# Conditioning matmuls with the condition vectors standing, four contraction chunks in the array's column quarters

## The chip, the cores and the metric

One core of a Trainium2 chip runs the whole kernel in one launch. The metric is the device time in microseconds (us); the kernel before was run three times. TensorE is PE in the profile (PEld its weight loads), VectorE DVE, ScalarE ACT, GpSimd POOL and SyncE SP.

## The reference, cut to what matters

One decoder layer for 1024 prompt rows (one condition vector) and 8 sample rows (one condition vector each): a mixer of latent attention (MLA) and three groups of dilated attention, then a channel mixer of experts (PEER). All of it is float32. What the change touches is the conditioning: nine vectors of 1024 numbers against a matrix of 1024 x 6144.

```python
def ada_terms(c, w_ada, b_ada):
    m = (jax.nn.silu(c) @ w_ada + b_ada)[:, None, :]
    return jnp.split(m, N_ADA, axis=-1)          # sh1, sc1, gt1, sh2, sc2, gt2

def modulate(x, g, shift, scale):
    return rms_norm(x, g) * (1.0 + scale) + shift

h = modulate(x, lw['norm_mix_g'], sh1, sc1)       # needs the first two terms
x = x + gt1 * (y @ lw['w_out'])                   # the third
h2 = modulate(x, lw['norm_ffn_g'], sh2, sc2)      # the fourth and fifth
x = x + gt2 * peer(h2, ...)                       # the sixth
```

## The kernel before

The kernel is a row of stages with a barrier of all engines between most of them. Activations lie with features on the 128 partitions: the contraction of 1024 is KD = 8 chunks of 128. NSA = 8 sample rows and one prompt make 1 + NSA = 9 condition columns. The matrix `w_ada` lies in HBM in slices of 128 output features, [128, 8, 128], 512 KB each, 48 of them. A float32 matmul shows as two records in the profile, each with its weight load.

For each slice PE runs eight matmuls, one for each contraction chunk: the slice's chunk is the standing operand (128 x 128 weights), the nine columns of `silu_c` are the moving one, and the result [128 features, 9] accumulates in a bank, already turned as the rest of the kernel wants it. The 48 slices are worked in three places, 16 in each:

- Stage A, `stage_ada_and_norm` (slices 0 to 15; L321). SP loads the slices into four slots, a slot is loaded again when its matmuls are done; POOL's queue loads `x` in eight chunks, ACT's queue the small constants, the identity among them. ACT squares each chunk of x into one of two buffers (L268), and PE sums the squares over partitions with a matrix of ones, three matmuls of 344 columns a chunk (`squares_sum`, L313). The order on PE is by hand: slices 0 to 3, sums 0 and 1, slices 4 and 5, sums 2 and 3, slices 6 and 7, sums 4 and 5, slices 8 and 9, sums 6 and 7, slices 10 to 15. After the last sum ACT takes three roots (L272), DVE three reciprocals (L287) and eight products of x (L292); then DVE adds the bias to the conditions (`add_bias`, L200), forms the gains (L208), and DVE and ACT write hT (L302, L277). The next stage's first matmuls (L416) read hT.
- G0 and G1, `stage_attention` of dilated groups 0 and 1, with a finisher object (`StoreOutput`, `StoreAndScore`) whose hooks are called between the attention's steps. There are 32 units, (tile b, head h), and per unit PE turns the probabilities (L696), makes the scores of the unit after next (L668), calls `finish.beside(pe, u)`, and multiplies the values of the unit before (L679). DVE adds the mask (L758), takes the maximum (L762) and copies the result out (L783), ACT takes exponentials (L722) and copies turned probabilities (L739). A unit sees one or two blocks of 128 keys: in G0 one in tile 0, else two; in G1 one in every second tile. `beside` works one slice in each odd unit (L1306). POOL loads the slices into four slots in `d_w1`, and after the first four the next group's weights (2 MB); a slot is loaded again when PE is done with it (L1323). After the last unit DVE adds the bias. In G1 DVE also scores the sample's cached keys, two large operations (L1364, L1366) in each tile, whose 1 MB SP loads two at a time.

Elsewhere the kernel already has matmuls whose results go to a quarter of the partitions: L972 (MLA of the samples) and L1638 (third dilated group), both float32 with 32 columns of weights.

Of the kernel before, what the change touches and what calls it, by code (L numbers as in the profile page):

```python
# [25 lines left out]
P = 128  # L26
# [23 lines left out]
EARLY, MIX_BATCHES = 2, 30  # L50
ADA = 6
MSCALE = QK ** -0.5
DSCALE = DE ** -0.5
# [158 lines left out]
def stage_ada_and_norm(c):  # L212


    nc, IN = c.nc, c.IN
    SL = 4
    BY_ACT = 3
    with ExitStack() as ctx:
# [11 lines left out]
        x_in = [c.sem(f"norm_x_in{k}") for k in range(KD)]  # L230
        c_in, small_in, silu, mm = c.sem("ada_c_in"), c.sem("ada_small_in"), c.sem("ada_silu"), c.sem("ada_mm")
        sig_done, ones_done = c.sem("ada_sig"), c.sem("ada_ones")
        s = {t: c.sem("norm_" + t) for t in ("sq", "sum", "root", "inv", "xn", "gains")}
        NOW = 2 * KD
        out = c.ps[0][:, 0:NOW * (1 + NSA)]
        gs, sh = c.gs[:, 0], c.mod[:, 0]
        with nc.Block() as block:
            @block.sync
            def _(sp):
                sp.dma_start(cT[:], IN["cT"]).then_inc(c_in, 16)  # L240
                for n in range(NOW):
                    if n >= SL:
                        sp.wait_ge(mm, n - SL + 1)
                    sp.dma_start(w[n % SL][:], IN["w_ada"][n]).then_inc(w_in[n % SL], 16)
                for m in range(2):
                    sp.dma_start(c.w_q[:, m], IN["w_q"][m]).then_inc(c.mla_in, 16)
                for dst, src in ((c.w_kv, "w_kv"), (c.w_uq, "w_uq"), (c.w_uk, "w_uk"), (c.w_uv, "w_uv")):
# [10 lines left out]
            def _(act):  # L258
                for dst, src in ((bT, "b_adaT"), (c.gT, "gainsT"), (c.rows, "row_gains"), (c.ident, "ident"),
                                 (c.rot, "rot"), (c.masks, "masks"), (c.iota, "iota")):  # L260
# [13 lines left out]
                act.wait_ge(s["gains"], 1)  # L274
                for k in range(BY_ACT):
# [4 lines left out]
            def _(dve):  # L280
                dve.memset(c.ones[:], 1.0).then_inc(ones_done, 1)
                dve.memset(c.eps[:], EPS).then_inc(ones_done, 1)
                dve.wait_ge(sig_done, 1)
                dve.tensor_tensor(sc[:], sig[:], cT[:], ALU.mult).then_inc(silu, 1)
                for i in range(NCH):
# [7 lines left out]
                dve.wait_ge(mm, NOW)  # L293
                dve.wait_ge(small_in, 112)
                add_bias(dve, c, 0, out)
# [12 lines left out]
            def _(pe):  # L308
# [325 lines left out]
def stage_attention(c, name, heads, width, QT, KT, V, span, finish, normed):  # L634
# [15 lines left out]
    with ExitStack() as ctx:  # L650
# [32 lines left out]
        with nc.Block() as block:  # L683
# [64 lines left out]
            def _(dve):  # L748
# [21 lines left out]
                def outputs(u):  # L770
# [13 lines left out]
                    ins.then_inc(s["out"], 1)  # L784

                maxima(0)
                maxima(1)
# [20 lines left out]
class Finish:  # L808

    turn_at = 1  # L810

    def space(self, room, ctx):
        pass
# [465 lines left out]
class StoreOutput(Finish):  # L1279
# [3 lines left out]
    def __init__(self, c, g, w):  # L1283
# [4 lines left out]
        self.ada = (2, 4, None)[g]  # L1288
        self.slots = [w[1][:, :, j * P:(j + 1) * P] for j in range(4)]
        self.w_in = [c.sem(f"da{g}_w_in{j}") for j in range(4)]  # L1290
        self.ada_mm, self.next_in = c.sem(f"da{g}_ada_mm"), c.sem(f"da{g}_next_in")

    def tensor(self, pe, b, o, s):
# [5 lines left out]
    def beside(self, pe, u):  # L1299

        if not self.ada or u % 2 == 0:
            return
        m, n = u // 2, 1 + NSA
        pe.wait_ge(self.w_in[m % 4], 16 * (m // 4 + 1))
        for k in range(KD):
            ins = pe.matmul(self.c.ps[7][:, m * n:(m + 1) * n], self.slots[m % 4][:, k, :], self.c.silu_c[:, k, :],  # L1306
                            start=(k == 0), stop=(k == KD - 1))
        ins.then_inc(self.ada_mm, 1)

    def vector(self, dve):  # L1310
        if self.ada:
            dve.wait_ge(self.ada_mm, 2 * KD)
            add_bias(dve, self.c, self.ada, self.c.ps[7][:, 0:2 * KD * (1 + NSA)])
# [3 lines left out]
    def gpsimd(self, pool, s):  # L1317
        for m in range(2 * KD if self.ada else 0):
            if m == 4:
                pool.dma_start(self.w[0][:], self.c.IN["w_dil"][self.g + 1]).then_inc(self.next_in, 16)  # L1320
            if m >= 4:
                pool.wait_ge(self.ada_mm, m - 3)
            pool.dma_start(self.slots[m % 4], self.c.IN["w_ada"][self.ada * KD + m]).then_inc(self.w_in[m % 4], 16)  # L1323
        if self.ada:
# [9 lines left out]
class StoreAndScore(StoreOutput):  # L1334
# [7 lines left out]

    def space(self, room, ctx):
        part = lambda i: room[:, i * 2 * GW:(i + 1) * 2 * GW].rearrange("p (b f) -> p b f", f=GW)
        self.key, self.query = [part(i) for i in range(2)], [part(2 + i) for i in range(2)]
# [1752 lines left out]
def lay_out(x):  # L3098
# [6 lines left out]
    out["cT"] = fm(np.concatenate([a["c_prompt"], a["c_sample"]]))  # L3105
    out["w_ada"] = feature_tiles(w["w_ada"], P)
    out["b_adaT"] = np.ascontiguousarray(col(w["b_ada"]))
# [67 lines left out]
```

## Time and profile before

| what | value |
|---|---|
| runs | 4145.33, 4144.62, 4136.46 us; median 4144.62 |
| profiled execution: span | 4156.9 us |
| PE busy, DVE busy, ACT busy | 3734.1, 2761.3, 1273.8 us |
| mean granted TensorE clock | 0.924 |
| stage A ends, G0 starts, G1 starts | 79, 729, 994 us |

The span runs from the first to the last instruction of one profiled execution; the page lists no other time of it, and it is 12.3 us longer than the median of the runs. The granted clock is a share of 2.4 GHz, 0.50 being 1.2 GHz; the first 26 us of the execution have no clock record and are shown as 1.00. "x16" counts records, "idle before" is what the engine stood before them. Records of PE overlap, so what a group costs is read from its start to the next group's start.

### The profile page before, as it was taken

The numbers are of one execution on the slowest core, as the hardware profiler recorded it, in microseconds if no ns is written. First come the engines' busy times: TensorE is split into PE (matmuls) and PEld (weight loads), VectorE is DVE, ScalarE is ACT, GpSimd is POOL, SyncE is SP. The second block draws the span as 40 slices with busy tenths as digits, with TensorE's granted clock in tenths as the row PEclk, the third lists the DMA queues.
The fourth block names the chain that finished last, engine by engine and source line by source line (L and its number), as shares of the span: only waits on it lengthen the run. The fifth ranks groups of instructions, "written<-read, shape, count | busy, mean of one in ns | idle before, by whom it ended". The sixth has DMA issues, their size and how long they took to land.

```text
span 4156.9 us, 43318 instructions
## 1 busy us (share of the span) xinstructions
PE 3734.1 (90%) x14246; PEld 2472.0 (59%) x14246; DVE 2761.3 (66%) x6595; ACT 1273.8 (31%) x3289; POOL 897.8 (22%) x737
## 2 busy tenths in 40 slices
PE   8898989998998899997998777799999999999896
PEld 6576357888986887884454455345444544445443
DVE  2764553352454458876989998567687667967867
ACT  1565442332233323533222577311111111111111
POOL 0000000100001002422222222334333333333332
PEclk8989989797698899999999899999999999999997
DMA  4000110403313435877887678999999999999997
GB/s 166 7 1 31 42 41 6 143 28 125 112 51 118 162 132 195 327 281 295 314 314 293 257 302 336 386 408 408 409 387 400 407 409 375 404 400 411 380 359 286
DMA packets 263501, 1029.86 MB, mean 248 GB/s; under 512 B 28874, under 2 KB 106082, under 8 KB 178290
## 3 DMA queue, kind: packets, MB, share of 16 engines
q0 software_dynamic: 102720, 726.74, 44.4%
q1 hardware_dynamic: 140834, 290.68, 19.1%
q10 hardware_dynamic: 19728, 9.70, 0.8%
q8 instruction: 115, 1.88, 0.2%
q14 instruction: 104, 0.85, 0.1%
HBM read 979.92 MB, written 47.12 MB: 247 GB/s over the span
## 4 chain that ended last, share of the span: by engine, by line
PE 23%; DMA 15%; DVE 12%; issue 2%; ACT 2%; POOL 0%; SPq 0%; DVEq 0%; ACTq 0%; POOLq 0%
DMA ff_room<-in_v 11%; PE banks L2958 9%; PE banks L2944 8%; DVE ff_rows L2624 3%; PE banks L2933 3%; DMA ff_rows<-in_uv,pk_expert 2%; PE banks L2881 2%; DMA mx_x<-gates_dram 2%; DVE mx_x L2650 1%; DVE pk_eq L2265 1%; DVE o_mla_tops L2270 1%; DVE region L2590 1%; DVE ff_acc L2590 1%; DVE pk_eq L2268 1%; PE banks L2832 0%
## 5 line engine op out<-in xcount | busy, mean ns | idle before, releaser
L2958 PE MATMUL banks<-ff_room,mx_x 128*128 128x512 f32 x1536 | 704.8, 610 | 58.7 <-DMA ff_room<-in_v 42.8
L2624 DVE CUSTOM_DVE_ANT_0 ff_rows<-ff_rows,ff_h_row 128x1024 f32<-128x1024 f32 x588 | 696.8, 1221 | 76.3 <-DMA ff_rows<-in_uv,pk_expert 50.4
L2944 PE MATMUL banks<-mx_x,ff_room 128*128 128x384 f32 x2048 | 684.1, 487 | 12.0 <-ACT mx_x L2807 12.0
L2528 POOL DMA_INDIRECT ff_rows<-in_uv,region x324 | 413.1, 1275 | 819.1 <-DVE region L2590 544.4
L2944 PEld LDWEIGHTS banks<-mx_x,ff_room 128*128 128x128 f32 x2048 | 389.6, 191 | 311.9 <-issue 75.4
L2958 PEld LDWEIGHTS banks<-ff_room,mx_x 128*128 128x128 f32 x1536 | 298.0, 195 | 421.6 <-issue 341.3
L2528 POOL DMA_INDIRECT ff_rows<-in_uv,pk_expert x256 | 316.2, 1235 | 673.5 <-PE banks L2933 323.9
L2933 PE MATMUL banks<-ff_rows,o_mla_tops 128*128 128x512 f32 x664 | 336.3, 655 | 81.9 <-ACT o_mla_tops L2718 81.9
L2590 DVE SCALAR_TENSOR_TENSOR region<-ff_rows,ff_a,region 128x1024 f32<-128x1024 f32 x254 | 326.4, 1285 | 4.6
L2706 ACT ACTIVATE ff_gelu<-ff_dots 128x2 f32<-128x2 f32 x294 | 59.4, 202 | 792.9 <-DVE ff_dots L2624 792.6
L180 PE MATMUL banks<-d_w_high,h_high 128*128 128x512 f32 (+1 forms) x648 | 274.5, 424 | 21.9 <-DVE d_w_low L187 21.0
L2665 DVE TENSOR_TENSOR mx_x<-mx_x 128x384 f32<-128x384 f32 x128 | 71.3, 557 | 321.7 <-DMA mx_x<-gates_dram 196.0
L2933 PEld LDWEIGHTS banks<-ff_rows,o_mla_tops 128*128 128x128 f32 x664 | 133.3, 209 | 246.9 <-issue 145.3
L182 PE MATMUL banks<-d_w_high,h_low 128*128 128x512 f32 (+1 forms) x648 | 264.2, 408 | 0.0
L181 PE MATMUL banks<-d_w_low,h_high 128*128 128x512 f32 (+1 forms) x648 | 264.1, 407 | 0.0
L2807 ACT ACTIVATE mx_x<-banks 128x384 f32<-128x384 f32 x128 | 62.7, 490 | 637.2 <-PE banks L2944 637.1
L758 DVE TENSOR_TENSOR banks<-banks,region 128x128 f32<-128x128 f32 (+1 forms) x160 | 53.5, 334 | 228.1 <-PE banks L668 223.0
L180 PEld LDWEIGHTS banks<-d_w_high,h_high 128*128 128x128 f32 (+1 forms) x648 | 166.4, 257 | 46.5 <-DVE d_w_low L187 10.4
L1843 POOL DMA_INDIRECT mx_rows<-in_uv,region x60 | 100.0, 1667 | 428.8 <-DVE region L2287 263.4
L182 PEld LDWEIGHTS banks<-d_w_high,h_low 128*128 128x128 f32 (+1 forms) x648 | 166.8, 257 | 20.4
L181 PEld LDWEIGHTS banks<-d_w_low,h_high 128*128 128x128 f32 (+1 forms) x648 | 167.7, 259 | 18.3
L2590 DVE SCALAR_TENSOR_TENSOR ff_acc<-ff_rows,ff_a,ff_acc 128x1024 f32<-128x1024 f32 x134 | 172.2, 1285 | 2.6
(492 smaller groups left out, 6304.5 us busy)
## 6 DMA issues: line engine op xcount, KB each, us to landing
ff_room<-in_uT SPq DMA_DIRECT2D x128, 512.0 KB, 16.3
ff_room<-in_v SPq DMA_DIRECT2D x128, 512.0 KB, 23.1
mx_x<-gates_dram SPq DMA_DIRECT2D x128, 192.0 KB, 17.6
d_w<-in_w_dil POOLq DMA_DIRECT2D x9, 2048.0 KB, 8.3
d_w<-in_w_ada POOLq DMA_DIRECT2D x32, 512.0 KB, 4.5
mx_w<-in_w_gate SPq DMA_DIRECT2D x24, 512.0 KB, 6.0
gates_dram<-ff_rows SPq DMA_DIRECT2D x3, 4096.0 KB, 14.8
w_ada<-in_w_ada SPq DMA_DIRECT2D x16, 512.0 KB, 4.6
```

Of the source, the lines that this page charges most:

```text
L180: pe.matmul(out, w[0], x[0], start=start, stop=False)
L181: pe.matmul(out, w[0], x[1], start=False, stop=False)
L182: return pe.matmul(out, w[1], x[0], start=False, stop=stop)
L1843: pool.indirect_dma_start(out=ring[:, r, :], out_offset=None, in_=IN["uv"][:, :], in_offset=bass.IndirectOffsetOnAxis(ap=at, axis=0))\
L2528: pool.indirect_dma_start(out=rows[r][:, :], out_offset=None, in_=IN["uv"][:, :], in_offset=bass.IndirectOffsetOnAxis(ap=at, axis=0))\
L2590: ins = dve.scalar_tensor_tensor(out=y[:], in0=v, scalar=weight, in1=y[:], op0=ALU.mult, op1=ALU.add)
L2624: ins = dve.tensor_tensor_reduce(rows[r][:, 0:D], rows[r][:, 0:D], h_row[i % 2][:], 1.0, 0.0, ALU.mult, ALU.add, dots[:, place[B], j:j + 1])
L2665: dve.tensor_tensor(blocks(ad[e % 2]), blocks(ge[e % 2]), g2[e // 2 % 2][:, :, :, e % 2], ALU.mult)\
L2881: ins = pe.matmul(Q[:, i, 0:CL], w[n % 2][:, k, :], c.h2[:, k, NE + i * CL:NE + (i + 1) * CL], start=(k == 0), stop=(k == KD - 1))
L2933: ins = pe.matmul(A[:, half], diag[:, n % DB, j], rows[r][:, D + half * 512:D + (half + 1) * 512], **ends)
L2944: ins = pe.matmul(SD[:, 0:ND], u[e % 4][:, k, :], hd[:, k, :], start=(k == 0), stop=(k == KD - 1))
L2958: ins = pe.matmul(Y[j][:, half], ad[e % 2][:, j * P:(j + 1) * P], v[e % 4][:, half_rows[half]], start=(e == 0), stop=(e == NK - 1))
```

## The change

Operands change sides. `w_ada` lies in slabs of AW = 256 features, [128, 8, 256], 1 MB each, eight in each of the three places. The nine condition columns, padded with zeros to 32 (`padded`), are the standing operand, and the slab's 256 columns move. Chunk k writes the partitions of quarter k % 4, so four chunks go to four column quarters of the array, and chunks 4 to 7 accumulate on 0 to 3 (`ada_rows`). The bank then holds four partial sums, each 9 of 32 rows by 256 columns. ACT copies it to SBUF. Two matmuls a slab (`ada_columns`) turn it back: the copied rows are the weights, the moving operand is a 128 x 9 matrix with a one in each quarter's row n for column n (`column_picks`, summed from the identity), which adds the quarters.

In stage A there are three slots of 1 MB for four of 512 KB; the identity is loaded by SP ahead of the slabs, not by ACT; PE's order is slab 0, slab 1, sums 0 and 1, turn 0, slab 2, sums 2 and 3, turn 1, and so on; ACT copies slab k - 2 after it has squared chunk k (slabs 0 to 5), and slabs 6 and 7 after the roots. In G0 and G1 there are two slots of 1 MB; slab m is worked in unit 4m, copied by ACT after its copy of that unit, and turned back in unit 4m + 2; DVE pads and picks ahead of its first maximum.

```diff
+AW, QUAD = 2 * P, P // 4
...
+def padded(dve, wide, silu):
+    dve.tensor_copy(wide[:, :, 0:1 + NSA], silu)
+    return dve.memset(wide[:, :, 1 + NSA:], 0.0)
+def ada_rows(pe, acc, wide, w):
+    for k in range(KD):
+        g = k % 4
+        ins = pe.matmul(acc[g * QUAD:(g + 1) * QUAD, :], wide[:, k, :], w[:, k, :], start=(k < 4), stop=(k >= 4))
+    return ins
+def ada_columns(pe, out, rows, sel, n):
+    for j in range(AW // P):
+        at = (n * (AW // P) + j) * (1 + NSA)
+        ins = pe.matmul(out[:, at:at + 1 + NSA], rows[:, j * P:(j + 1) * P], sel, start=True, stop=True)
+    return ins
+def column_picks(dve, sel, ident):
+    return dve.tensor_reduce(sel, ident.rearrange("p (g n) -> p n g", n=QUAD)[:, 0:1 + NSA], AX.X, ALU.add)
...
 def stage_ada_and_norm(c):
-    SL = 4
+    SL = 3
-        w = [sb(f"w_ada{j}", [P, KD, P]) for j in range(SL)]
+        w = [sb(f"w_ada{j}", [P, KD, AW]) for j in range(SL)]
-        NOW = 2 * KD
+        NOW, KEPT = 2 * D // AW, 6
             def _(sp):
                 sp.dma_start(cT[:], IN["cT"]).then_inc(c_in, 16)
+                sp.dma_start(c.ident[:], IN["ident"]).then_inc(ident_in, 16)
...
             def _(act):
+                def kept_rows(n):
+                    act.wait_ge(mm, n + 1)
+                    if n >= 2:
+                        act.wait_ge(col_mm, n - 1)
+                    act.activation(rows[n % 2][:], acc[n % 2], ACT.Copy).then_inc(rows_done, 1)
                 for k in range(KD):
...
                     act.activation(sq[k % 2][:], x[:, k], ACT.Square).then_inc(s["sq"], 1)
+                    if k >= KD - KEPT:
+                        kept_rows(k - KD + KEPT)
                 act.wait_ge(s["sum"], KD)
...
+                for n in range(KEPT, NOW):
+                    kept_rows(n)
...
             def _(pe):
-                pe.wait_ge(silu, 1)
+                pe.wait_ge(silu, 2)
                 for n in range(NOW):
                     pe.wait_ge(w_in[n % SL], 16 * (n // SL + 1))
-                    for k in range(KD):
-                        ins = pe.matmul(out[:, n * (1 + NSA):(n + 1) * (1 + NSA)], w[n % SL][:, k, :],
-                                        sc[:, k, :], start=(k == 0), stop=(k == KD - 1))
-                    ins.then_inc(mm, 1)
-                    if n in (3, 5, 7, 9):
-                        squares_sum(n - 3)
-                        squares_sum(n - 2)
+                    if n >= 2:
+                        pe.wait_ge(rows_done, n - 1)
+                    ada_rows(pe, acc[n % 2], wide, w[n % SL]).then_inc(mm, 1)
+                    if n:
+                        for k in range(2 * (n - 1), min(2 * n, KD)):
+                            squares_sum(k)
+                        columns(n - 1)
+                columns(NOW - 1)
...
 class StoreOutput(Finish):
-        self.slots = [w[1][:, :, j * P:(j + 1) * P] for j in range(4)]
+        self.slots = [w[1][:, :, j * AW:(j + 1) * AW] for j in range(2)]
     def beside(self, pe, u):
-        m, n = u // 2, 1 + NSA
-        pe.wait_ge(self.w_in[m % 4], 16 * (m // 4 + 1))
-        for k in range(KD):
-            ins = pe.matmul(self.c.ps[7][:, m * n:(m + 1) * n], self.slots[m % 4][:, k, :], self.c.silu_c[:, k, :],
-                            start=(k == 0), stop=(k == KD - 1))
-        ins.then_inc(self.ada_mm, 1)
+        if u % 4 == 0:
+            if m == 0:
+                pe.wait_ge(self.wide_done, 2)
+            else:
+                pe.wait_ge(self.rows_done, m)
+            pe.wait_ge(self.w_in[m % 2], 16 * (m // 2 + 1))
+            ada_rows(pe, self.c.ps[7][:, AW:2 * AW], self.wide, self.slots[m % 2]).then_inc(self.ada_mm, 1)
+        if u % 4 == 2:
+            pe.wait_ge(self.rows_done, m + 1)
+            ada_columns(pe, self.c.ps[7], self.rows, self.sel, m).then_inc(self.col_mm, 1)
+    def after_copy(self, act, u):
+        if not self.ada or u % 4 != 0:
+            return
+        m = u // 4
+        act.wait_ge(self.ada_mm, m + 1)
+        if m:
+            act.wait_ge(self.col_mm, m)
+        act.activation(self.rows, self.c.ps[7][:, AW:2 * AW], ACT.Copy).then_inc(self.rows_done, 1)
     def gpsimd(self, pool, s):
-        for m in range(2 * KD if self.ada else 0):
-            if m == 4:
+        for m in range(2 * D // AW if self.ada else 0):
+            if m == 2:
                 pool.dma_start(self.w[0][:], self.c.IN["w_dil"][self.g + 1]).then_inc(self.next_in, 16)
-            if m >= 4:
-                pool.wait_ge(self.ada_mm, m - 3)
+            if m >= 2:
+                pool.wait_ge(self.ada_mm, m - 1)
```

## Rows read from the trace of the kernel before

**Rows 1.** The page's first line.
```profile
span 4156.9 us, 43318 instructions
```

**Rows 2.** Groups by line, engine and form, stage A (0 to 80 us).
```profile
L313 PE MATMUL banks<-norm_sq,ones 128*128 128x344 f32 x48 | 25.1, 704 | 0.0
```

**Rows 3.** Instructions in order of time, stage A: start, us, engine, line.
```profile
58.08 1.43 ACT L272 ACTIVATE norm_root<-banks,eps 128x344 f32<-128x344 f32 x3 [7.96 <-PE banks L313]
...
74.47 0.30 DVE L200 TENSOR_TENSOR mod<-banks,region 128x144 f32<-128x144 f32 x1
...
83.88 25.43 PEld L416 LDWEIGHTS banks<-hT,mla_w_q 128*128 128x128 f32 x88 [0.24 <-issue]
```

**Rows 4.** DMA queue of SP, 1.5 to 7 us, then 7 to 14: packets, MB, share.
```profile
q1 hardware_dynamic: 379, 0.93, 56.1%
...
q1 hardware_dynamic: 314, 1.16, 40.6%
```

**Rows 5.** By stretch: us; busy PE, PEld, DVE, ACT, POOL; clock; DMA share; GB/s.
```profile
729.00:761.00 32.00, 29.51 (x121) 27.64 (x122) 9.27 (x27) 9.10 (x30) 7.64 (x9) 0.50 0.55 192
761.00:808.00 47.00, 46.67 (x357) 43.14 (x356) 24.07 (x66) 19.46 (x66) 7.07 (x8) 0.97 0.40 134
1001.00:1093.00 92.00, 91.75 (x396) 88.42 (x397) 40.53 (x93) 21.53 (x79) 10.60 (x12) 0.50 0.59 201
248.00:392.00 144.00, 143.24 (x960) 114.75 (x959) 80.00 (x254) 97.53 (x276) 0.00 (x0) 1.00 0.00 1
```

**Rows 6.** Instructions of PE in order of time, G0 at 769 to 773 us.
```profile
769.69 0.60 PE L668 MATMUL banks<-d_K,d_Q 128*128 128x256 f32 x2
...
770.91 0.60 PE L668 MATMUL banks<-d_K,d_Q 128*128 128x256 f32 x2
771.35 1.85 PE L1306 MATMUL banks<-region,d_w 128*128 128x9 f32 x16
773.05 0.69 PE L679 MATMUL banks<-d_V,da_pT 128*128 128x128 f32 x4
```

**Rows 7.** Groups by line and form, DVE, G1 (993.6 to 1107 us).
```profile
L1364 DVE TENSOR_TENSOR d_room<-d_room 128x1024 f32<-128x1024 f32 x8 | 9.7, 1215 | 0.0
...
L783 DVE COPY da_o<-banks 128x128 f32<-128x128 f32 x32 | 9.3, 289 | 52.1 <-PE banks L679 50.4 <-ACT da_prob L722 1.6
L758 DVE TENSOR_TENSOR banks<-banks,region 128x256 f32<-128x256 f32 x16 | 6.9, 430 | 6.6 <-PE banks L668 6.5
L762 DVE TENSOR_REDUCE da_o<-banks 128x1 f32<-128x256 f32 x16 | 6.8, 424 | 0.6
L758 DVE TENSOR_TENSOR banks<-banks,region 128x128 f32<-128x128 f32 x16 | 4.8, 297 | 52.6 <-PE banks L668 52.5
```

**Rows 8.** L972 by stretch: us, PE, PEld, clock; its weight loads, ns minimum/median/maximum.
```profile
540.58:544.29 3.71, 3.71 (x72) 3.43 (x76) 0.50 0.02 4
544.29:546.26 1.97, 1.97 (x64) 1.72 (x56) 0.86 0.00 0
...
L972 PEld LDWEIGHTS banks<-ms_rows,ms_pT x128: 110/177/177, 540.6 to 546.0; 128*32 128x32 f32 x128
```

**Rows 9.** Instructions of PE in order of time around L1638.
```profile
1340.32 1.05 PE L1638 MATMUL banks<-d_room,d_w 128*32 128x512 f32 x4
1341.30 0.49 PE L679 MATMUL banks<-d_V,da_pT 128*128 128x128 f32 x2
```

**Rows 10.** Instructions in order of time: first slice and first bias, G0, then G1.
```profile
734.23 3.58 PE L1306 MATMUL banks<-region,d_w 128*128 128x9 f32 x16 [1.37 <-DMA d_w<-in_w_ada]
...
814.65 0.30 DVE L200 TENSOR_TENSOR mod<-banks,region 128x144 f32<-128x144 f32 x1
...
1001.25 3.58 PE L1306 MATMUL banks<-region,d_w 128*128 128x9 f32 x16 [4.33 <-DMA d_w<-in_w_ada]
...
1106.43 0.30 DVE L200 TENSOR_TENSOR mod<-banks,region 128x144 f32<-128x144 f32 x1
```

**Rows 11.** DMA of G1, 993 to 1107 us.
```profile
DMA packets 6930, 21.09 MB, mean 185 GB/s; under 512 B 652, under 2 KB 652, under 8 KB 6796
```

More of the change, by code:

```diff
@@ L222, in stage_ada_and_norm @@
         sc, bT = c.silu_c, c.b_adaT
-        w = [sb(f"w_ada{j}", [P, KD, P]) for j in range(SL)]
+        w = [sb(f"w_ada{j}", [P, KD, AW]) for j in range(SL)]
+        wide, sel = sb("silu_wide", [P, KD, QUAD]), sb("ada_sel", [P, 1 + NSA])
+        rows = [sb(f"ada_rows{i}", [P, AW]) for i in range(2)]
         x = sb("norm_x", [P, KD, TOK])
@@ L231, in stage_ada_and_norm @@
         c_in, small_in, silu, mm = c.sem("ada_c_in"), c.sem("ada_small_in"), c.sem("ada_silu"), c.sem("ada_mm")
+        ident_in, rows_done, col_mm = c.sem("ada_ident_in"), c.sem("ada_rows_done"), c.sem("ada_col_mm")
         sig_done, ones_done = c.sem("ada_sig"), c.sem("ada_ones")
         s = {t: c.sem("norm_" + t) for t in ("sq", "sum", "root", "inv", "xn", "gains")}
-        NOW = 2 * KD
-        out = c.ps[0][:, 0:NOW * (1 + NSA)]
+        NOW, KEPT = 2 * D // AW, 6
+        out = c.ps[0][:, 0:2 * KD * (1 + NSA)]
+        acc = [c.ps[4 + i][:, 0:AW] for i in range(2)]
         gs, sh = c.gs[:, 0], c.mod[:, 0]
@@ L258, in _ @@
             def _(act):
-                for dst, src in ((bT, "b_adaT"), (c.gT, "gainsT"), (c.rows, "row_gains"), (c.ident, "ident"),
+                for dst, src in ((bT, "b_adaT"), (c.gT, "gainsT"), (c.rows, "row_gains"),
                                  (c.rot, "rot"), (c.masks, "masks"), (c.iota, "iota")):
@@ L283, in _ @@
                 dve.wait_ge(sig_done, 1)
-                dve.tensor_tensor(sc[:], sig[:], cT[:], ALU.mult).then_inc(silu, 1)
+                c.vstep(dve, dve.tensor_tensor(sc[:], sig[:], cT[:], ALU.mult))
+                padded(dve, wide, sc[:]).then_inc(silu, 1)
+                dve.wait_ge(ident_in, 16)
+                column_picks(dve, sel[:], c.ident[:]).then_inc(silu, 1)
                 for i in range(NCH):
@@ L292, in _ @@
                     dve.tensor_tensor(xn[:, k], x[:, k], inv[:], ALU.mult).then_inc(s["xn"], 1)
-                dve.wait_ge(mm, NOW)
-                dve.wait_ge(small_in, 112)
+                dve.wait_ge(col_mm, NOW)
+                dve.wait_ge(small_in, 96)
                 add_bias(dve, c, 0, out)
@@ L315, in squares_sum, with columns @@
                     ins.then_inc(s["sum"], 1)
-                pe.wait_ge(silu, 1)
+                def columns(n):
+                    pe.wait_ge(rows_done, n + 1)
+                    ada_columns(pe, out, rows[n % 2], sel[:], n).then_inc(col_mm, 1)
+                pe.wait_ge(silu, 2)
                 for n in range(NOW):
                     pe.wait_ge(w_in[n % SL], 16 * (n // SL + 1))
-                    for k in range(KD):
-                        ins = pe.matmul(out[:, n * (1 + NSA):(n + 1) * (1 + NSA)], w[n % SL][:, k, :],
-                                        sc[:, k, :], start=(k == 0), stop=(k == KD - 1))
-                    ins.then_inc(mm, 1)
-                    if n in (3, 5, 7, 9):
-                        squares_sum(n - 3)
-                        squares_sum(n - 2)
+                    if n >= 2:
[6 more added lines that the diff above has]
+                columns(NOW - 1)
 def normed_rows(dve, c, x, ss, root, inv, gain, width, sqrt_done, tn, ss_done):
@@ L784, in outputs @@
                     ins.then_inc(s["out"], 1)
+                finish.before(dve)
                 maxima(0)
@@ L810, with before @@
     turn_at = 1
+    def before(self, dve):
+        pass
     def space(self, room, ctx):
@@ L1288, in __init__ @@
         self.ada = (2, 4, None)[g]
-        self.slots = [w[1][:, :, j * P:(j + 1) * P] for j in range(4)]
-        self.w_in = [c.sem(f"da{g}_w_in{j}") for j in range(4)]
+        self.slots = [w[1][:, :, j * AW:(j + 1) * AW] for j in range(2)]
+        self.w_in = [c.sem(f"da{g}_w_in{j}") for j in range(2)]
         self.ada_mm, self.next_in = c.sem(f"da{g}_ada_mm"), c.sem(f"da{g}_next_in")
+        self.wide_done, self.rows_done, self.col_mm = (c.sem(f"da{g}_{t}") for t in ("wide", "rows", "col_mm"))
     def tensor(self, pe, b, o, s):
@@ L1299, in beside, with space, before @@
     def beside(self, pe, u):
-        if not self.ada or u % 2 == 0:
+        m = u // 4
+        if not self.ada:
             return
-        m, n = u // 2, 1 + NSA
-        pe.wait_ge(self.w_in[m % 4], 16 * (m // 4 + 1))
-        for k in range(KD):
-            ins = pe.matmul(self.c.ps[7][:, m * n:(m + 1) * n], self.slots[m % 4][:, k, :], self.c.silu_c[:, k, :],
-                            start=(k == 0), stop=(k == KD - 1))
-        ins.then_inc(self.ada_mm, 1)
+        if u % 4 == 0:
[8 more added lines that the diff above has]
+            ada_columns(pe, self.c.ps[7], self.rows, self.sel, m).then_inc(self.col_mm, 1)
+    def space(self, room, ctx):
+        if self.ada:
+            sb = lambda t, shape: ctx.enter_context(self.c.nc.sbuf_tensor(f"da{self.g}_{t}", shape, F32))[:]
+            self.wide, self.sel = sb("silu_wide", [P, KD, QUAD]), sb("ada_sel", [P, 1 + NSA])
+            self.rows = sb("ada_rows", [P, AW])
+    def before(self, dve):
+        if self.ada:
+            padded(dve, self.wide, self.c.silu_c).then_inc(self.wide_done, 1)
+            column_picks(dve, self.sel, self.c.ident[:]).then_inc(self.wide_done, 1)
+    def after_copy(self, act, u):
+        if not self.ada or u % 4 != 0:
+            return
+        m = u // 4
+        act.wait_ge(self.ada_mm, m + 1)
+        if m:
+            act.wait_ge(self.col_mm, m)
+        act.activation(self.rows, self.c.ps[7][:, AW:2 * AW], ACT.Copy).then_inc(self.rows_done, 1)
     def vector(self, dve):
         if self.ada:
-            dve.wait_ge(self.ada_mm, 2 * KD)
+            dve.wait_ge(self.col_mm, 2 * D // AW)
             add_bias(dve, self.c, self.ada, self.c.ps[7][:, 0:2 * KD * (1 + NSA)])
@@ L1343, in space @@
     def space(self, room, ctx):
+        super().space(room, ctx)
         part = lambda i: room[:, i * 2 * GW:(i + 1) * 2 * GW].rearrange("p (b f) -> p b f", f=GW)
@@ L3105, in lay_out @@
     out["cT"] = fm(np.concatenate([a["c_prompt"], a["c_sample"]]))
-    out["w_ada"] = feature_tiles(w["w_ada"], P)
+    out["w_ada"] = feature_tiles(w["w_ada"], AW)
     out["b_adaT"] = np.ascontiguousarray(col(w["b_ada"]))
```

2 lines of the change are left out of this document (1 added, 1 removed).

## The prediction, made before the changed kernel was run

> **What bounds the kernel now.** The change touches three stretches, so I read stages, not the page's shares. The page gives only the span [rows 1]: 4156.9 us in the profiled execution, 12.3 us (0.3%) above the median of the runs. I make savings in the profile's microseconds and take them off the median, 4144.6; run-to-run spread is some 9 us, so about 0.2% (8 us) is what a measurement can tell from no change.
>
> Stage A (0 to 79 us), read in the instructions in order of time: the three square roots on ACT start at 58.08, right after the last sum of squares on PE, and the first DVE instruction that uses the condition's products (L200) starts at 74.47, 16.4 us later, behind reciprocals and products of DVE that end only then [rows 3]. So the chain is sums of squares, root, DVE; PE's condition matmuls cost time where they stand between the sums. The sums (48 records of PE; an f32 matmul is two) take 25.1 us [rows 2]; the next stage runs 88 weight loads, each with a matmul of the same shape, in 25.43 us, 0.289 each [rows 3], so 48 would take 13.9 us. They run mostly at the lower of the clock's two levels, 1.2 of 2.4 GHz.
>
> Stages G0 and G1 (dilated attention of groups 0 and 1), read in the table by stretch: PE is busy 29.5 of 32, 46.7 of 47 and 91.8 of 92 us, DVE about half of it or less [rows 5]. PE bounds both. The clock is 0.50 in G0 to 761, 0.97 after, and 0.50 through G1, although PE never rests there [rows 5]. The rest of the kernel is behind barriers and simply moves.
>
> **What a removed slice costs.** One slice of 128 conditions is 16 records whose weights are 128 x 128 and whose moving side has 9 columns. At the full clock they hold PE from 771.35 to 773.05, 1.7 us [rows 6], so 0.107 us a record; double that, 3.4 us, at half. Sixteen slices a stage: 27 or 55 us of PE, three times.
>
> **What takes their place, per slab of 256 columns (eight a stage).** Quarter matmuls: 16 records, 32 columns of weights, 256 moving columns. The nearest row is L972: f32, 32-column weights, 128 moving columns, four quarters in turn. Its first 64 records take 3.71 us at clock 0.50, 0.058 each; the other 64 take 1.97 us at 0.86, 0.031 each [rows 8]. One after the other, 128 columns would cost 0.107 (full) or 0.213 (half), so the quarters overlap 3.5 to 3.7 fold. I scale to 256 columns: 16 x 0.062 = 1.0 us full, 16 x 0.116 = 1.9 us half. Below, nothing under a quarter of 16 x 0.213, 0.85 us; above, no overlap, 3.4 us full and 6.8 half.
> Turning back: two matmuls, four records of the removed kind, 0.43 or 0.85 us.
> The copy by ACT (128 x 256 out of a bank): DVE works on that size in 0.43 us [rows 7], I take 0.4; it hides behind PE, because the columns of a slab are asked for two units later in G0 and G1 and one slab later in A. ACT does wait for the rows before its next exponential, but that exponential's maxima are then only just out: 0.4 us of delay, inside the 1.5 us that PE needs before it uses them.
> Entering and leaving the quarters: L1638's four records of 512 columns, two quarters at a time, hold PE from 1340.32 to 1341.30, 0.98 us, where two times two at 4 x 0.107 make 0.86 [rows 9]; so 0.12 us a slab. The Trainium skill's TensorEngine Tiling page (Key Properties) says that changing the tiling mode drains TensorE, which speaks against such interleaving; by the 0.12 us of this row it costs 24 x 0.12 = 3 us in all, which I leave in.
> So a slab costs 1.55 us full, 2.9 half, for 3.4 and 6.8 before. Padding of the vector and the picks are three small DVE instructions a stage, none larger than the 0.43 us one above, which run while PE waits for its first slab; without that cover 1 us a stage.
>
> **Stage A.** SP's queue moved 0.93 MB by 7 us and 1.16 MB more by 14 [rows 4]; slab 0 (1.05 MB, with the identity moved ahead of it on that queue, 0.07) lands at 8.5 and slab 1 at about 14.7 us, and PE, in its order, does nothing else between. From 14.7 on to the last sum: slabs 1 to 4, eight sums, three turns, at full 4 x 1.0 + 13.9 + 1.3 = 19.2 us. I take the first 7 us at half, as the sums began so: 14.7 + 7 + 15.7 = 37.4. The new order then keeps ACT's root behind the copy of slab 5 (turn 0.4, slab 1.0, copy 0.4) and the root's table load, which now follows that copy (1.3): 40.5 against 58.08, 17.6 us earlier; DVE's 16.4 us follow unchanged, and the last slabs (some 5 us of PE) hide under them. All at half: 14.7 + 38.4 + 4.4 = 57.5, a gain of 1. Later loads are no bound: 1.16 MB in 7 us took 40.6% of the DMA engines [rows 4], so all move 0.41 MB/us, and the stretch's 13.9 MB (slabs 8.4, x 4.2, constants 1.3) are in by 36 us. I take 16.
>
> **G0.** The first slab held PE until 734.23 [rows 10]. It is now asked for one unit sooner and has twice the bytes; at some 0.3 MB/us 0.5 MB more make it 736.1. A unit without conditions takes 1.22 us at full (769.69 to 770.91) [rows 6]; the first four have one block instead of two (half of that). 4 x 0.6 + 28 x 1.22 + 8 x 1.55 = 49.0; 7 us at half add 3.5; 2.5 for the tail: 791 against L200 at 814.65 [rows 10]: 24 us. All at half there is no friction, and a unit is its ten passes, 2 x 1.07 (0.107 a pass): 4 x 1.07 + 28 x 2.13 + 8 x 2.9 = 87, with 3 for the tail 826, a loss of 11. I take 22.
>
> **G1.** Here DVE scores the sample's keys as well. Half of the tiles have one block: DVE per tile is 4 x (0.30 + 0.29 + 0.29) + 2.42 = 5.9 us or 4 x (0.43 + 0.42 + 0.29) + 2.42 = 7.0 [rows 7] (0.30 is the mask's one-block form; its maximum, 0.42, I shorten alike), with 14 starts of 0.05 us 6.6 and 7.7; PE at full needs 4 x 0.6 + 1.55 = 4.0 and 6.4. DVE becomes the bound: 4 x (6.6 + 7.7) = 57 us. The first slab came at 1001.25 [rows 10], behind SP's key loads; its second half makes it 1003.5. 1003.5 + 57 + 4 = 1064.5 against L200 at 1106.43: 42 us. At half PE bounds: tiles of 7.2 and 11.4 us, 74 in all, end 1080.5, gain 26. The stage moves 21.09 MB [rows 11], 51 us at 0.41 MB/us; that leaves little room in 57, and what comes late in it costs. I take 36.
>
> **The clock** is the choice on which most hangs. The row that is nearest: L972's quarters began at 0.50, after PE had waited, and stood at 0.86 in their second half [rows 8], so matmuls in quarters, one after the other, did not keep it down. The MLA attention, the same code with no condition slices beside it, ran 144 us at 1.00 with PE busy throughout [rows 5]; G1 with them stayed at 0.50. So I expect half at each stage's start, where PE waits for its slab, then full. In G1, where PE will rest under DVE, it may fall back at times; that is in the 36.
>
> **The sum:** 16 + 22 + 36 = 74; 4144.6 - 74 = 4071. With friction nowhere, 18 + 25 + 43: 4059; with a little less than I allow at the starts 4050.
>
> **The rivals.**
> 1. The clock stays at half in one or more of the stages. For it: G1 before, 92 us busy at 0.50 [rows 5]. Against: L972. One stage alone: 4086 (A), 4104 (G0), 4081 (G1); all three: 1 - 11 + 26 = 16, 4129. Chance 0.22.
> 2. The quarters' weight loads don't hide. The Trainium skill, TensorE: Matmul & The Clock Gate (What overlaps and what doesn't), says that a weight load overlaps matmuls in flight only where the row group differs; column quarters share theirs. What it would do here: a load of 32 columns is 0.110 us at the least [rows 8], 16 of them 1.8 us a slab: 9 us in A ahead of the last sum, 14 in G0, 3 in G1 (DVE's bound hides the rest): 4097. Against: in L972 a record takes 0.031 to 0.058 us in all, less than its own load, so loads and matmuls overlap there. Chance 0.05.
> 3. Slower: the quarters take turns, and in the slow clock. Place: each slab; price at half 6.8 + 0.85 + 0.12 = 7.8 us for 6.8 now. G0 would take 64 + 62 + 10 = 136 for 86 us (its fast 47 us lost too), G1 51 + 62 + 13 = 126 for 113, A: 8.5 + 8 x 7.8 + 27.8 of sums = 99 for L200's 74: 25 more. Together 4145 + 50 + 13 + 25 = 4233. It decides from the point where overlap at half is under 2.8 fold: rival 1's 16 us, spread over 24 slabs, are 0.67 us a slab, 1.9 becoming 2.5. L972 shows 3.7 at that clock. Chance 0.04.
> 4. It does nothing that shows: clock at half everywhere and the slabs late besides, by 8 us or more over the three stages. Chance 0.05.
>
> **How the numbers follow.** My forecast, 4050 to 4090, has 0.64. Rivals 1 and 2 (0.27) lie between 4081 and 4129, most of rival 1 in one stage alone, under 4106. The range 4050 to 4110 leaves out rivals 3, 4, the worst of 1, and a better outcome, together under 0.2. Faster by over 0.2%: 0.64 + 0.22 + 0.05 = 0.91; same 0.05; slower 0.04.
>
> **What would show it.** Right: quarter records of a slab within 1.0 to 1.9 us; the root starting near 40 us; G0's L200 some 64 us after the stage's first instruction (85 now), G1's some 77 (113 now); clock near 1.0 in most of both; DVE busy over 0.8 in G1. Wrong: a slab over 2.5 us; the root still after 50; clock 0.50 through G0 or G1; PE or DVE waiting on the loads of slabs or keys again and again in G1.

## The result and the profile after

The changed kernel takes 4111.63 us (median of 7 runs, 4107.84 to 4120.23), beside 4143.3 us for the kernel before (7 runs, 4122.05 to 4145.33): a ratio of 0.9941, 95% interval 0.9924 to 0.9959, so some 24 us (17 to 31) faster by the ratio and 32 by the medians. The direction was forecast. The size was not: 4071 was forecast, and 4111.6 lies just over the range's upper end of 4110.

The page's first line, beside [rows 1]:

```profile
span 4113.1 us, 42793 instructions
```

**Stage A** came nearly as forecast. Instructions in order of time: start, us, engine, line (L208 is now the quarter matmuls, L216 the turn, L307 a square of x, L313 the roots, L228 the first bias).

```profile
9.57 1.94 PE L208 MATMUL banks<-w_ada,silu_wide 128*32 128x256 f32 x16 [9.57 <-DMA w_ada<-in_w_ada]
...
36.05 1.06 ACT L307 ACTIVATE norm_sq<-norm_x 128x1032 f32<-128x1032 f32 x1 [2.23 <-DMA norm_x<-in_xT]
...
40.99 1.07 PE L208 MATMUL banks<-w_ada,silu_wide 128*32 128x256 f32 x16
...
41.99 0.61 PE L216 MATMUL banks<-ada_sel,ada_rows 128*128 128x9 f32 x4
...
42.28 1.42 ACT L313 ACTIVATE norm_root<-banks,eps 128x344 f32<-128x344 f32 x3
...
58.68 0.30 DVE L228 TENSOR_TENSOR mod<-banks,region 128x144 f32<-128x144 f32 x1
```

A slab's 16 records take 1.94 us where the stage begins and 1.07 at the full clock (forecast 1.9 at half and 1.0). The first 26 us have no clock record; in G0 a slab takes 1.92 us where 0.50 was granted. The next group, the turn, begins 1.0 us after the slab. The roots start at 42.28 (forecast 40.5, 58.08 before) and the first bias at 58.68, 15.8 us earlier than in [rows 3].

**G0 and G1** did not come as forecast. By stretch, as in [rows 5], over the whole of each stage: us; busy PE, PEld, DVE, ACT, POOL; clock; DMA share; GB/s.

```profile
712.00:796.00 84.00, 61.52 (x404) 44.49 (x404) 33.86 (x99) 30.71 (x105) 7.66 (x9) 0.80 0.42 148
976.00:1067.00 91.00, 55.74 (x368) 39.47 (x367) 46.92 (x115) 27.09 (x105) 7.65 (x9) 0.79 0.62 229
```

From its first weight load to its bias, G0 takes 83.6 us, where it took 85.3 before, and G1 91.7, where it took 112.9. PE, which [rows 5] showed busy nearly throughout, now stands idle for 22 of 84 us and 35 of 91. What stands in its place is in the waits of DVE (engine, line, waited for, us in all, times, longest), G0 first, then G1:

```profile
DVE banks L809 <- DMA o_group<-da_o: 18.8, 6, 4.4
...
DVE banks L809 <- DMA o_group<-da_o: 21.0, 6, 5.1
```

L809 is the mask, the first thing that DVE does to a unit's scores. The mask of a tile's first unit waits until the outputs of the tile two before have been stored, because the maxima, sums and outputs of both share one of two buffers `da_o`. Six times in each stage (tiles 2 to 7) DVE waits for that store. Instructions in order of time around one of them, in G0:

```profile
732.70 1.07 PE L208 MATMUL banks<-d_w,da_silu_wide 128*32 128x256 f32 x16
...
734.10 0.88 POOL L1404 DMA_DIRECT2D d_w<-in_w_ada  x1 [6.69 <-PE banks L208]
...
734.84 0.33 SPq L1411 DMA_DIRECT2D o_group<-da_o  x1
...
740.07 0.43 DVE L809 TENSOR_TENSOR banks<-banks,region 128x256 f32<-128x256 f32 x1 [3.88 <-DMA o_group<-da_o]
...
740.99 0.47 ACT L773 ACTIVATE da_prob<-banks,da_o 128x256 f32<-128x256 f32 x1 [4.12 <-DVE da_o L813]
```

PE is done with a slab, so POOL starts the next 1 MB slab at 734.10, and 0.7 us later SP starts the 260 KB store. Both move at once, and the mask starts at 740.07, 5.2 us after the store was issued. The DMA queues, from 738 to 740 us (packets, MB, share of 16 engines; q0 is the slab, q1 the store):

```profile
q0 software_dynamic: 159, 0.60, 72.9%
q1 hardware_dynamic: 97, 0.17, 22.0%
```

The stores' landing in G0 (713 to 795 us):

```profile
DMA to landing us min/median/max: 2.0/5.1/5.7
```

The kernel before, where a slab was 512 KB, had these stores land in a median of 2.8 us in G0.

A long wait has a second price. Slices of 12 us in G0, columns as above:

```profile
724.00:736.00 12.00, 10.58 (x88) 7.77 (x89) 7.38 (x21) 6.12 (x23) 1.76 (x2) 1.00 0.67 241
736.00:748.00 12.00, 8.53 (x53) 5.95 (x52) 4.09 (x12) 3.85 (x13) 0.88 (x1) 0.72 0.35 111
```

The clock had risen to 1.00 as forecast. In the second slice, which holds the wait of 3.9 us shown above, PE rests, the mean granted clock is 0.72, and 53 records hold PE for 8.53 us, where 88 held it for 10.58 just before. The first of the six waits, 1.8 us in the first slice, left the clock at 1.00.

So three theories. **Theory 1:** the store, beside the larger slab, lands late; DVE's mask waits, PE idles, its clock falls. **Theory 2:** the attention is now so quick that even a store that lands undisturbed has too little lead. **Theory 3:** the clock falls of itself, because quarter matmuls keep too little of TensorE busy, and the waits matter less.

### The profile page after: what moved, and what is told of

It reads as the page before. It is cut to its first block, busy times and chain, and to the rows that moved or that the text cites. A ratio compares the mean times of both kernels' runs of the same rounds, so it can differ in the third digit from the quotient of the medians.

```text
span 4113.1 us, 42793 instructions
## 1 busy us (share of the span) xinstructions
PE 3621.2 (88%) x13958; PEld 2337.2 (57%) x13958; DVE 2760.5 (67%) x6604; ACT 1277.0 (31%) x3313; POOL 892.2 (22%) x721
## 4 chain that ended last, share of the span: by engine, by line
PE 23%; DMA 15%; DVE 13%; issue 2%; ACT 1%; POOL 0%; SPq 0%; DVEq 0%; ACTq 0%; POOLq 0%
DMA ff_room<-in_v 10%; PE banks L3040 9%; PE banks L3026 8%; DVE ff_rows L2706 3%; PE banks L3015 3%; DMA ff_rows<-in_uv,pk_expert 3%; PE banks L2963 2%; DMA mx_x<-gates_dram 2%; DVE mx_x L2732 1%; DVE region L2672 1%; DVE pk_eq L2347 1%; DVE o_mla_tops L2352 1%; DVE ff_acc L2672 1%; DVE pk_eq L2350 0%; PE banks L2914 0%
## 5 line engine op out<-in xcount | busy, mean ns | idle before, releaser
L3015 PE MATMUL banks<-ff_rows,o_mla_tops 128*128 128x512 f32 x664 | 337.7, 657 | 83.2 <-ACT o_mla_tops L2800 83.2
L181 PE MATMUL banks<-d_w_high,h_high 128*128 128x512 f32 (+1 forms) x648 | 273.9, 423 | 21.9 <-DVE d_w_low L188 21.1
L2963 PE MATMUL banks<-mx_x,ff_room 128*128 128x388 f32 x512 | 172.4, 489 | 0.0
```

The source lines that it names most:

```text
L181: pe.matmul(out, w[0], x[0], start=start, stop=False)
L2963: ins = pe.matmul(Q[:, i, 0:CL], w[n % 2][:, k, :], c.h2[:, k, NE + i * CL:NE + (i + 1) * CL], start=(k == 0), stop=(k == KD - 1))
L3015: ins = pe.matmul(A[:, half], diag[:, n % DB, j], rows[r][:, D + half * 512:D + (half + 1) * 512], **ends)
```

## The experiments

The times stand beside runs of the kernel before on the same chips, 4139.33 us (median of 17) for experiments 1 to 4 and 4139.03 (of 19) for 5 to 7. The changed kernel was not run again beside them; distances to it are of medians, and the ratios give the same (0.9941 less 0.9814 is 1.27%, 53 us).

### Experiment 1: the output buffer claimed later

```diff
+        st = [sb(f"st{i}", [P, 2 * heads]) for i in range(2)] if finish.apart else [t[:, HW:] for t in o]
...
-                    if h == 0 and b >= 2:
+                    if h == 0 and b >= 2 and not finish.apart:
                         dve.wait_ge(finish.used, finish.per_tile * (b - 1))
...
-                    nm = ot[:, HW + h:HW + h + 1]
+                    nm = st[b % 2][:, h:h + 1]
...
                 def outputs(u):
...
+                    if finish.apart and h == 0 and b >= 2:
+                        dve.wait_ge(finish.stored[b % 2], 16 * (b // 2))
+                    if finish.apart and h == heads - 1:
+                        dve.tensor_copy(ot[:, HW:], st[b % 2][:]).then_inc(finish.kept, 1)
```

> In G0 and G1 the maxima and sums of a tile are kept in two small buffers of their own, so that VectorE claims an output buffer only at the tile's first output, three steps of its order after the mask at which it claimed it before (one copy of 8 columns per tile is added). Theory 1 (the store, beside the 1 MB slab on the DMA engines, lands late, VectorE's mask waits for it, TensorE idles and its clock falls): the mask's waits for the store, 18.8 us in G0 and 21.0 us in G1, go to under 2 us each; the granted clock in both stages goes from 0.63 to 0.80 to over 0.9; G0 goes from 83.6 us to between 60 and 70, G1 from 91.7 to between 74 and 84; the whole kernel is 22 to 42 us below the changed kernel, near 4080 us. Theory 2 (the faster attention leaves too little lead even for a store that lands undisturbed) expects the same of this run. Theory 3 (the clock falls because the matmuls in quarters leave TensorE too little busy, whatever waits there are): the waits for the store go, but the clock stays at 0.65 to 0.85 and other waits fill most of the place; 5 to 15 us below the changed kernel.

Measured: 4060.03 us (4057.03 to 4066.95, 5 runs), ratio to before 0.9814 [0.9783, 0.9845]: 52 us below the changed kernel, more than expected, and 77 us below the kernel before. G0 takes 56.8 us and G1 67.1, both under what was expected; the clock over the whole of each is 0.91 and 0.87 (over 0.9 was expected). No wait of DVE for the store is left. By stretch, the two stages and two slices of G0:

```profile
712.00:769.00 57.00, 51.12 (x404) 38.61 (x404) 35.24 (x108) 30.25 (x105) 7.66 (x9) 0.91 0.61 218
948.00:1015.00 67.00, 48.38 (x368) 35.73 (x368) 47.59 (x124) 26.38 (x105) 7.65 (x9) 0.87 0.84 311
...
724.00:736.00 12.00, 12.00 (x102) 9.15 (x102) 8.75 (x26) 7.36 (x26) 1.77 (x2) 1.00 0.75 270
736.00:748.00 12.00, 12.00 (x103) 9.15 (x101) 8.69 (x26) 7.07 (x25) 1.76 (x2) 1.00 0.65 204
```

In these slices PE is busy all the time and the clock stays at 1.00 with a slab in every tile: theory 3 falls. The stores are not much quicker (a median of 5.1 us before this edit). Their landing in G0:

```profile
DMA to landing us min/median/max: 2.0/4.0/5.2
```

Only nobody waits for them. The 26.8 us that G0 gave back are made of the 18.8 us of waiting and of the clock: the same 404 records of PE hold it for 51.1 us, where they held it for 61.5. In G1 it is 21.0 and 7.4 (55.7 to 48.4) for 24.7. Either sum is a few us more than the gain, since PE can work on in a part of a wait (1.65 us of the 3.9 us shown above).

### Experiment 2: the slab started after the store

```diff
             if m >= 2:
                 pool.wait_ge(self.ada_mm, m - 1)
+            if m >= 3:
+                pool.wait_ge(self.used, 16 * (m - 2))
```

> GpSimd starts the load of each 1 MB slab from the fourth on only when the store of the tile before has landed; nothing else differs from the changed kernel. Theory 1 (the slab delays the store): the store lands in 2.6 to 3.2 us again instead of a median of 5.1 us in G0, the mask's waits for it fall from 18.8 us to under 9 us in G0; in G1, where the key loads of the samples also run, they fall from 21.0 to under 14 us; 8 to 22 us below the changed kernel, unless a slab then comes late at TensorE, which would show as a wait on the slab of over 1 us. Theory 2 (too little lead even for an undisturbed store): the waits stay over 14 us in G0 although the landing is shorter, and the time is within 5 us of the changed kernel.

Measured: 4083.4 us (4075.09 to 4086.54, 5 runs), ratio 0.986 [0.9829, 0.9891], 28 us below the changed kernel, again more than expected. The landing of the stores in G0, then DVE's waits in G0 and G1:

```profile
DMA to landing us min/median/max: 2.0/2.0/3.7
...
DVE banks L809 <- DMA o_group<-da_o: 6.8, 5, 2.5
...
DVE banks L809 <- DMA o_group<-da_o: 8.6, 5, 2.2
```

So with the slab held back 12.0 of the 18.8 us of waiting go in G0 and 12.4 of the 21.0 in G1 (theory 1). In G0 the rest stays when the store lands in a median of 2.0 us (theory 2); in G1 the median is 2.9 us (5.6 in the changed kernel), so there the rest isn't too little lead alone. Theory 1 is the larger part, not the whole. G0 takes 67.2 us and G1 75.2, some six tenths of the way to experiment 1 in G0 and two thirds in G1.

### Experiment 3: the first stage alone

The classes `StoreOutput` and `StoreAndScore` are those of the kernel before, with their slices from a second copy of the weights.

```diff
     out["w_ada"] = feature_tiles(w["w_ada"], AW)
+    out["w_ada_half"] = feature_tiles(w["w_ada"], P)
...
-            pool.dma_start(self.slots[m % 2], self.c.IN["w_ada"][self.ada * D // AW + m]).then_inc(self.w_in[m % 2], 16)
+            pool.dma_start(self.slots[m % 4], self.c.IN["w_ada_half"][self.ada * KD + m]).then_inc(self.w_in[m % 4], 16)
```

> Only the first stage has the change; G0 and G1 take their products, their slabs of 128 columns and their waits as in the kernel before (the weights are given in both layouts). Stage by stage the gain was 15.8 us in the first stage. If the stages' gains add up: 4144 less 16, so 4124 to 4132 us, and the first stage's last product at 58 to 59 us as in the changed kernel. Theories 1, 2 and 3 agree here; if it is over 4138 us, the first stage's gain is lost behind it and the accounts by stages are wrong.

Measured: 4131.5 us (4113.33 to 4138.57, 12 runs), ratio 0.9978 [0.9961, 0.9995]: 9 us, from 2 to 16. The first bias, in the instructions in order of time:

```profile
59.58 0.30 DVE L228 TENSOR_TENSOR mod<-banks,region 128x144 f32<-128x144 f32 x1
```

The stage does what it did in the full change; the median is just inside the 4124 to 4132 that were expected, but against the runs of before the interval makes 16 us its best case. The next run shows why.

### Experiment 4: the kernel before, profiled a second time

> The kernel before, unchanged, for a second profile. In the first the granted clock was 0.50 through most of G1 and for the first 32 us of G0, and the execution lay 12 us above the median. If that is how the kernel before runs, G0 takes 85 us and G1 113 us again. If it was that execution alone, G1 takes under 105 us with a clock over 0.6, and part of the 21 us by which G1 came out shorter was not the change's.

Measured: 4144.44 us (one run). The first bias (L200 there), by the same view as in experiment 3, and the two stages by stretch:

```profile
67.10 0.30 DVE L200 TENSOR_TENSOR mod<-banks,region 128x144 f32<-128x144 f32 x1
...
722.00:807.00 85.00, 81.74 (x500) 75.69 (x498) 33.96 (x96) 28.53 (x97) 14.64 (x17) 0.76 0.43 146
986.00:1095.00 109.00, 99.84 (x464) 94.67 (x464) 49.06 (x114) 26.85 (x97) 14.69 (x17) 0.55 0.56 193
```

In stage A this execution's bias comes 7.4 us earlier than in [rows 3], so the gain there is 8 to 16 us, by which execution of before it is set against. Experiment 5, whose stage A is that of the kernel before, has it at 66.5 us, so [rows 3] is the one that stands apart. PE was busy without a gap from 26 to 48.6 us in all three; the granted clock there was 0.70, 0.85 and 0.92, and the roots start at 58.1, 50.7 and 48.7 us. G1 takes 108.8 us at a clock of 0.55, neither the 113 nor the under 105 that were expected; experiments 3 and 5, whose G1 is that of the kernel before or nearly, show 106.1 and 112.9. The slow clock of G1 is how the kernel before runs, and its length varies by some 7 us.

### Experiment 5: the kernel before with the late claim

The edit of experiment 1, in the kernel before.

> The kernel before with nothing but the late claim of the output buffers (statistics in two small buffers). If the late claim were a gain of its own, whatever the products cost, it would take tens of us off here too. Theory 1 (the wait for the store only decides once the products are short): VectorE's mask waited 3.8 us for stores in G0 and 2.2 in G1, while TensorE was busy for 82 of 85 and 100 of 109 us; those waits vanish and others take their place, and the time is within 6 us of the kernel before, near 4137 us.

Measured: 4136.57 us (4124.33 to 4154.99, 12 runs), ratio 0.9994 [0.9971, 1.0018]. By stretch, G0 and G1:

```profile
720.00:806.00 86.00, 82.30 (x500) 76.19 (x500) 34.96 (x105) 29.16 (x97) 14.71 (x17) 0.76 0.44 145
985.00:1098.00 113.00, 104.96 (x464) 100.25 (x463) 50.00 (x122) 27.02 (x97) 14.70 (x17) 0.52 0.54 186
```

The late claim alone is worth nothing that these runs can tell (from 12 us faster to 7 slower): PE bounds the stages. The 77 us of experiment 1 are the changed products', and the store's wait had hidden two thirds of them.

### Experiment 6: all chunks in one quarter

```diff
-        g = k % 4
-        ins = pe.matmul(acc[g * QUAD:(g + 1) * QUAD, :], wide[:, k, :], w[:, k, :], start=(k < 4), stop=(k >= 4))
+        ins = pe.matmul(acc[0:QUAD, :], wide[:, k, :], w[:, k, :], start=(k == 0), stop=(k == KD - 1))
```

(with the late claim; the copy and the turn take 32 rows)

> The late claim of experiment 1, and the eight chunks of a slab all in the first quarter of the columns, one behind the other, so that nothing is left to add when they are turned back. If the quarters work beside each other as the forecast had it, the slab now takes 8 times the 379 ns of one matmul, 3.0 us, or 8 times 635 ns, 5.1 us, at the slower clock, where it took 1.0 to 1.1 and 1.9: in G0, which was TensorE-bound throughout with the clock at 1.00, 8 slabs by 2.0 us lengthen the stage from 56.9 to 71 to 78 us; in G1, where VectorE has slack of some 10 us, from 67.1 to 72 to 84 us; the first stage, which waits for ScalarE in part, by 4 to 14 us; in all 24 to 45 us above experiment 1, at 4084 to 4105 us. If the standing columns alone made the gain and the quarters nothing, it is within 4 us of experiment 1.

Measured: 4109.52 us (4102.75 to 4121.07, 6 runs), ratio 0.992 [0.9893, 0.9947], 49 us above experiment 1. The first stage's bias comes 8.3 us later than there, at 67.2; G0 takes 79.9 us and G1 83.2. One slab at the full clock, and the stages:

```profile
747.12 3.16 PEld L207 LDWEIGHTS banks<-d_w,da_silu_wide 128*32 128x32 f32 x16 [0.33 <-issue]
747.12 3.64 PE L207 MATMUL banks<-d_w,da_silu_wide 128*32 128x256 f32 x16
...
722.00:802.00 80.00, 74.21 (x404) 48.27 (x404) 35.04 (x107) 30.25 (x105) 7.66 (x9) 0.94 0.44 155
982.00:1065.00 83.00, 69.27 (x368) 44.34 (x368) 47.87 (x124) 27.21 (x105) 7.66 (x9) 0.92 0.70 251
```

A slab takes 3.64 us in one quarter and 1.07 in four, 3.4 fold. That is 2.6 us a slab, 20.6 of the 23.0 us in G0. The whole is a little dearer than was expected (24 to 45 us), since the slab takes 3.64 and not 3.0. Without the quarters 0.8% (33 us) of the 1.9% is left. By the profiles G0 gives 5.9 and G1 25.6 us against experiment 4, and stage A nothing. It does not come from cheaper products: 3.64 us a slab and its turn stand against 3.4 us for two slices at the full clock. What differs is the granted clock, 0.94 and 0.92 for 0.76 and 0.55.

### Experiment 7: the products two places later

```diff
-        if u % 4 == 0:
+        if u % 4 == 2:
...
-        if u % 4 == 2:
+        if u % 4 == 3:
```

(with the late claim; the copy is moved likewise)

> The late claim of experiment 1, and each slab's product two places later in TensorE's order (third unit of a tile instead of the first), its columns one place behind it. TensorE waits 3.5 us in G0 and 7.4 us in G1 for the first slab, and its clock is at 0.6 in these 12 us. If this wait is on the path: it goes to under 0.5 us in G0 and under 5 us in G1, the clock rises earlier, and the time is 4 to 10 us below experiment 1, at 4050 to 4056 us. Rival: the loads are what sets the pace there (DMA share 0.84 and 0.89 in the first 12 us of each stage), and the wait comes back at the second slab or at the next stage's weights, with the time within 3 us of experiment 1.

Measured: 4061.29 us (4050.12 to 4067.06, 6 runs), ratio 0.9806 [0.9776, 0.9836], no different from experiment 1. PE's waits for the slab, G0 and G1, and the first 12 us of G0:

```profile
PE banks L208 <- DMA d_w<-in_w_ada: 0.7, 1, 0.7
...
PE banks L208 <- DMA d_w<-in_w_ada: 4.9, 1, 4.9
...
714.00:726.00 12.00, 10.35 (x52) 7.04 (x51) 5.79 (x21) 5.38 (x20) 3.25 (x4) 0.60 0.87 346
```

The wait falls about as expected, from 3.5 to 0.7 us in G0 and from 7.4 to 4.9 in G1, but the first slab's matmuls still begin 6.2 us into G0 (6.4 in experiment 1), the clock there is 0.60 as it was 0.59, and G0 takes 57.1 us for 56.8. G1 took 63.5 for 67.1 in this one profile; the runs don't show it. The time is the rival's, within 3 us, but the wait does not come back at a later slab as the rival had it. Why G0 gives nothing back for 2.8 us less waiting stays open.

## Why the prediction was off

**The step that failed** is the account of G0 and G1: it asked which of PE and DVE would bound each stage once the products were short, and took it that nothing else stood between them. It gave G0 22 and G1 36 us in the sum. By the profiles they gave 1.8 and 21.1, because DVE's mask came to wait for the store of the outputs for 18.8 and 21.0 us, and PE's clock fell with the long ones. No rival had a store in it; the prediction's list of what would be wrong has PE or DVE "waiting on the loads of slabs or keys again and again in G1", which is this pattern with another transfer, and in both stages. The trace that the prediction was made from already held it: the same mask (L758 there) waits 3.9 us in three pieces for the store in G0, all three after 782 us, where the clock was already up, while PE, which bound the stage, stayed busy. DVE's waits there (729 to 816 us):

```profile
DVE banks L758 <- DMA o_group<-da_o: 3.9, 3, 1.7
```

That is what the prediction should have followed: a wait that costs nothing under a slower engine is the next bound once that engine is relieved. And the slab had doubled to 1 MB, so what shares the DMA engines with the store had grown too.

By the profiles, against the second one of before (experiment 4), the three stages gave 8.4, 2.2 and 17.1 us, 28 in all, which fits the 24 us [17 to 31] of the runs.

**What the other steps were worth** is seen in experiment 1. With the wait away the kernel takes 4060 us, 77 below the runs of before [64 to 90], where the sum gave 74. The parts: 28.5 us in G0 (29 against experiment 4; 22 taken, 24 worked out), 42 to 46 in G1 by which profile of before is used (36 taken, 42 worked out), and 8 to 16 in stage A (16 taken). That the total lies so near 74 is in part luck: G0 and G1 gave more than was taken, stage A less.

**Stage A**: the order came as forecast, with the bias within 0.2 us of the 16 taken and the roots 1.8 us later than worked out. Those 1.8 us are a wait that the prediction ruled out with "Later loads are no bound": the last chunk of x was in at 36 us, as estimated, but ACT had waited 2.2 us for it, and PE then waited 1.8 us for its square, with the DMA engines busy throughout from 26 to 45 us. The size of the term, 16, holds against the one profiled execution only; the runs of experiment 3 give 9 us [2 to 16]. The sum was made in that execution's microseconds and taken off the median of the runs, and the execution's clock in this stage was the lowest of the three profiled ones (experiment 4).

**The slab's price**: right, 1.07 and 1.94 us for 1.0 and 1.9; the scaling from [rows 8] by columns held. The overlap is 3.4 fold by experiment 6, for 3.5 to 3.7.

**The clock**: right where nothing waits. In experiment 1 it was 0.59 in G0's first 12 us and 1.00 in the slices after, as forecast, and rival 1 did not come. By the time alone it could have: with G0 at half it gave 4104, near the 4111.6 measured. The trace tells them apart: there PE would have been busy at 0.50, and here the clock is 1.00 from 724 to 738 us and falls only after PE has come to rest. The quarters, from which the clock was forecast, are not what the higher clock hangs on: experiment 6 was granted 0.94 and 0.92 without them.

**Rivals 2 and 3**: out. In four quarters the 16 records with their 16 loads take 1.07 us, 0.067 a record, less than the 0.110 us of one such load in [rows 8]. The Trainium skill's page TensorE: Matmul & The Clock Gate (What overlaps and what doesn't) has a load overlap matmuls in flight only where the row group differs; these quarters share it, and the trace does not agree with the rule here: a slab's loads, 0.59 us in all by their records, start with its matmuls and lie within the 1.07 us. In one quarter, in experiment 6, they take 0.228 each.

**The drain between the quarters and the full array** was put at 0.12 us a slab. It hardly shows: in G0 of experiment 1 slabs start every 6.22 us, four units at the 1.22 us of [rows 6] make 4.88 of it, and the 1.34 left are the slab's 1.0 and the turn's 0.36, where the forecast had 1.55 a slab.

**DVE as G1's bound**: right for the middle of the stage in experiment 1. Between 972 and 996 us DVE is busy 21.6 of 24, and from 960 us on PE waits for nothing but DVE (7.8 us). Over the whole stage DVE is busy 47.6 of 67 us, 0.71 where over 0.8 was named as the sign; the first 12 us, with PE's 7.4 us wait for the first slab, hold 2.1 us of it. The DMA engines are at 0.84 of the stage and at 1.01 in those 24 us, so the little room that the prediction saw there was used up; DVE waited 2.3 us for loads after 960 us.

## What to carry to other kernels

When the engine that bounds a stage is made faster, list every wait that the trace of before shows beside it, however short, and ask of each how much lead it will have left; a buffer that is free "just in time" under a slow engine is late under a fast one. A buffer claimed at its first real use instead of at the first small thing that shares it can then be worth as much as the change itself: here 52 us for two tiles of 8 columns, and nothing that shows while PE was the bound. And where a stage is worth some 0.3%, profile the kernel before twice: one execution of it was 7 us off in a stage, and the term of the sum with it.

## What the runs showed of the hardware

In G0 a 260 KB store that shares the DMA engines with 1 MB loads landed in a median of 5.1 us, and in 2.0 with those loads held back. The Trainium skill's page DMA: Bandwidth & Descriptors (Queues, rings and completion order) says that each engine goes round its queues packet by packet; the trace agrees as far as both queues moved in the same 2 us, 0.60 and 0.17 MB, the load 3.5 times as much.

With the products as they were, PE was busy for 100 of 109 us of G1 and was granted 0.55 (experiment 4); with the condition columns standing, even in a single quarter, it was busy 69 of 83 us and granted 0.92 (experiment 6). So a PE that hardly rests did not keep the clock up here; the other shape of the same products went with the higher clock, in quarters or not.
